# Four buffers for split weight units instead of six, and ten raw buffers instead of six

**Profile.** One profiled execution on the slowest core, in us unless ns is written; L12 is line 12 of the kernel. 1 busy time (PEld: TensorE's weight loads), 2 busy tenths in 40 slices (PEclk: granted clock), 3 DMA queues, 4 the chain that ended last, 5 costly groups with the idle time before them and its releaser, 6 DMA issues.

```text
span 784.0 us, 7443 instructions; the slowest of 8 cores (774.5 to 784.0 us)
## 1 busy us (share of the span) xinstructions
PE 673.1 (86%) x3083; PEld 349.2 (45%) x3083; DVE 212.2 (27%) x338; ACT 141.7 (18%) x189; POOL 5.1 (1%) x13
## 2 busy tenths in 40 slices
PE   7999999999999999999768767777676766778976
PEld 6886788888776666543112112121121111114523
DVE  6935976973433112140000000000000000001313
ACT  6813436453031111110000000000000000001201
POOL 0100000000000000000000000000000000000000
PEclk9999999999999999999999999999999999999999
DMA  8951185586389999999999999999999999999992
GB/s 240 324 173 55 54 261 157 172 264 193 107 245 326 341 315 324 318 339 319 335 336 325 334 326 328 328 322 343 320 340 333 323 338 315 332 334 322 336 316 82
DMA packets 63648, 219.43 MB, mean 280 GB/s; under 512 B 9080, under 2 KB 9336, under 8 KB 63616
## 3 DMA queue, kind: packets, MB, share of 16 engines
q1 hardware_dynamic: 63616, 218.98, 86.3%
HBM read 218.42 MB, written 0.52 MB: 279 GB/s over the span
## 4 chain that ended last, share of the span: by engine, by line
DMA 48%; PE 47%; DVE 3%; SPq 1%; issue 1%; ACT 0%; DVEq 0%; ACTq 0%
DMA raw_x<-stream 25%; DMA raw_w<-stream 15%; PE psB L506 9%; PE psA L405 7%; PE psA L406 7%; PE psA L407 7%; PE psA L506 3%; DMA ky<-stream 3%; DMA scratch<-stream 3%; DMA raw_k<-stream 2%; PE psB L405 2%; PE psB L406 2%; PE psB L407 2%; PE psA L521 2%; PE psA L631 1%; DVE ky L1011 1%
## 5 line engine op out<-in xcount | busy, mean ns | idle before, releaser
L1261 DVE SCALAR_TENSOR_TENSOR hr<-psA,rowp 128x256 f32<-128x256 f32 x16 | 6.8, 425 | 330.1 <-PE psA L521 330.1
L954 DVE TENSOR_TENSOR wl<-raw,wh 128x1024 fp32r<-128x1024 f32 x60 | 71.1, 1220 | 28.1 <-ACT wh L748 27.5
L748 ACT ACTIVATE wh<-raw 128x1024 fp32r<-128x1024 f32 x60 | 62.3, 1055 | 68.8 <-DMA raw<-stream 39.8
L903 ACT ACTIVATE hs<-psA 128x512 f32<-128x512 f32 x16 | 9.6, 598 | 339.8 <-PE psA L506 339.8
L506 PE MATMUL psA<-raw_x,zf 128*64 128x512 f32 x152 | 41.9, 635 | 16.9 <-DMA raw_x<-stream 16.9
L506 PE MATMUL psB<-raw_w,hr 128*64 128x512 f32 x164 | 43.5, 614 | 13.6 <-DMA raw_w<-stream 13.5
L506 PE MATMUL psB<-raw_x,hr 128*64 128x512 f32 x164 | 43.2, 613 | 13.0 <-DMA raw_x<-stream 12.9
L405 PE MATMUL psA<-xx,wh 128*128 128x512 f32 x128 | 50.9, 398 | 3.3 <-DVE wl L954 3.3
L506 PE MATMUL psA<-raw_w,zf 128*64 128x512 f32 x160 | 41.3, 611 | 12.5 <-DMA raw_w<-stream 12.3
L405 PE MATMUL psA<-wh,xx 128*128 128x512 f32 x128 | 51.5, 403 | 0.0
L407 PE MATMUL psA<-xx,wl 128*128 128x512 f32 x128 | 50.9, 397 | 0.0
(11 more groups left out here) (233 smaller groups left out, 806.7 us busy)
## 6 DMA issues: line engine op xcount, KB each, us to landing
raw<-stream SPq DMA_DIRECT2D x126, 512.0 KB, 11.1
raw_x<-stream SPq DMA_DIRECT2D x112, 512.0 KB, 18.9
raw_w<-stream SPq DMA_DIRECT2D x88, 512.0 KB, 19.1
raw_k<-stream SPq DMA_DIRECT2D x39, 512.0 KB, 18.9
raw_n<-stream SPq DMA_DIRECT2D x21, 512.0 KB, 19.5
scratch<-stream SPq DMA_DIRECT2D x14, 512.0 KB, 19.6
xin<-x_t SPq DMA_DIRECT2D x8, 512.0 KB, 13.6
ky<-stream SPq DMA_DIRECT2D x7, 512.0 KB, 19.6
```

The lines of the kernel that those rows point to most:

```text
L748: act.activation(hi_of(u), raw_of(u), ACT.Copy).then_inc(hi_ready, 1)
L903: act.activation(hs[:, c % 2, :], psA[:, S * (c % 2):S * (c % 2 + 1)], ACT.Copy).then_inc(hs_ready, 1)
L954: dve.tensor_tensor(lo_of(u), raw_of(u), hi_of(u).bitcast(F32), ALU.subtract).then_inc(low_ready, 1)
L1261: link(dve.scalar_tensor_tensor(out=r, in0=hidden_tile(c), scalar=0.0, in1=over_tiles(rowp[:, 1, :], NT), op0=ALU.max, op1=ALU.mult))
```

**Old kernel.**

| | us |
|---|---|
| median of 2 runs | 785.92 (785.48 to 786.36) |
| the profiled execution: its time | 785.75 |
| its span on the slowest core | 784.0 (all cores 774.5 to 784.0) |
| TensorE busy | 673.1 (86%) |
| VectorE busy | 212.2 (27%) |
| ScalarE busy | 141.7 (18%) |
| read from memory by a core | 218.42 MB, mean 279 GB/s |

**Computes.**

```python
D_MODEL = 2048; SEQ = 512; CHUNK = 64; D_FF = 8192      # everything is float32
def reference(x, p, ...):
    xn = rms_norm(h, g_mix_pre)
    proj = xn @ w_in                                  # 2048 x 5136
    q, k, v, o, gi, gf, u = jnp.split(proj, SPLITS, axis=-1)
    qk = silu(causal_depthwise_conv(concat([q, k]), w_qk_conv))
    cell = mlstm_chunkwise(q, k, v, log_i, log_f)     # 8 heads of 128, stabilised
    h_ml = sigmoid(o) * rms_norm(cell, g_mlstm)
    h_pool = multiscale_pool(u, w_pool, pool_scale)   # windows 2, 4, 8, 16
    mix = concat([h_ml, h_pool]) @ w_out
    h = h + rms_norm(mix, g_mix_post)
    ff = square(relu(rms_norm(h, g_ff_pre) @ w_ff1)) @ w_ff2
    h = h + rms_norm(ff, g_ff_post)
    gate = sigmoid(rms_norm(h, g_ple_gate) @ w_ple_gate)
    e = p @ w_ple_proj
    return h + rms_norm(e * gate, g_ple_post)
```

**Patch.**

`wh` and `wl` have four slots instead of six, which frees 16 KB of each partition; `raw` has ten instead of six. `raw_w`, which lies over `wh` and `wl`, has eight slots instead of twelve, so that the ring stays at 41. `LEAD_START`, which is `WS - 1`, goes from 5 to 3 with it: ScalarE and VectorE split up to three units ahead instead of five. With `RAW` above eight, all of the first eight units are issued between the eight parts of the input, where before it was six, and the loop goes on from unit 8.

```diff
-RAW, RAW_K, RAW_N, RAW_X, RAW_M, RAW_W = 6, 4, 3, 13, 3, 12
-WS = 6
+RAW, RAW_K, RAW_N, RAW_X, RAW_M, RAW_W = 10, 4, 3, 13, 3, 8
+WS = 4
 WARM = 16
 WARM_START = 20
 LEAD_START = WS - 1
@@ sync engine
                 if j < RAW:
                     load(j)
             ...
-            for u in range(RAW, UNITS):
+            for u in range(KT // 2, UNITS):
```

**Forecast.** TensorE was taken to bound the kernel up to about 293 us, then the full DMA engines. 785.9 us + 20 for TensorE's later arrival at `v1` - 5 for early slots = about 800 us; likeliest 799, range 786 to 807.

**After the run.** Run time went up by 3.0%.

The changed kernel takes 810.06 us (median of 9 runs, 808.1 to 811.61). The ratio to the kernel before, measured beside it, is 1.0303, with a 95% interval of 1.0284 to 1.0322: slower by 3.0%. The forecast was 799 us with a range up to 807; direction and place were right, the size was not. Here and in the experiments a median is over all executions of a kernel, while a ratio leaves out those in which the cores of one half of the chip ran at a lower clock and ended later. The profiled execution took 810.94 us, with spans from 797.9 to 809.2 us.

The account below looks back on a forecast made before the run.

Parts of the forecast that it names:

- What bounds the kernel: Whole kernel: TensorE bounds it to about 293 us, then DMA at 329 GB/s; stream landed near 225 us sets the end.
- Where the loss comes from: Before `v1`: VectorE's other work comes in pieces longer than three units' lead (4.2 us), so TensorE waits for unsplit units.
- four early slots: Stream between 190 and 210 us: up to four more units land while DMA stands idle, up to 6.4 us, counted as 5.
- The idle time: TensorE up to `v1`: stalls of 5.8, 8 and 3.7 us and about 3 in smaller places, about 20 us later.
- the unit behind the pooling sums: `v0 7`: wanted by TensorE at 209.8 us, but the pooling sums end at 212.2; 3.7 us idle with its split.
- the one behind the q rows and a k convolution: `v0 1`: wanted at 151 us, but VectorE works on q and k until 155.8 and only then splits; some 5.8 us idle.
- What the idle time does to the clock: Matmuls before `v1`: each priced at 0.225 us, from 89 in 20 us; no term for a lower clock.
- Some stalls will overlap waits that exist already: TensorE's stalls before `v1`: some were to overlap existing waits, so the likeliest time was put at 799 us, not about 800.
- The gain: Stream before DMA fills up: four slots worth up to 6.4 us, about one unit less for the shorter lead, counted 5.
- The rival, short stalls and 780 us: Stalls before `v1` shorter as data lies ready, early units count in full: 785.9 - 6 = 780 us; no separate chance.

**Why the prediction was right in its mechanism and 11 us short of the time.**

**What bounds the kernel: right.** The forecast had the end set by how much of the weight stream had landed when the DMA engines became full. Behind that point the pace is the same in both kernels, 329 and 330 GB/s at a DMA share of 1.00; the changed kernel only gets there later. At 340 us a core had read 71.0 MB instead of 79.0, and 8.0 MB at 329 GB/s are 24.3 us, as much as the kernel lost (24.1 us).

**Where the loss comes from: right.** The main cause of the 3.0% is the shorter lead of the splits: VectorE's other work comes in pieces longer than three units, and TensorE, which works through the units it has and then finds the next one unsplit, waits. With the lead alone cut from five to three, six split buffers and six raw slots left as they were, the kernel took 815.11 us, a ratio of 1.0394; the whole change with its four early slots held back, timed beside it, had 1.0377. On cores 0 to 5, which were slowed less than the other two in those runs, the way from the scaling of the gates (early in the split stage) to the first difference of the pooling inputs (in `v1`, near its end), called the two marks below, took 181.2 us with the lead alone, 181.1 in the changed kernel and 153.4 before. With the four split buffers of the change, but one more unit split right behind each wait and two more between the gate rows, TensorE's waits for `wl`, the low parts that VectorE writes, fell from 23.0 to 6.7 us and the ratio to 1.0053. So the number of buffers is not the main cause either.

**The idle time: right within 2 us.** The forecast put 3.7 us on the unit behind the pooling sums (3.68 us measured), 5.8 us on the one behind the q rows and a k convolution (5.49 us), and 20 us on the way to `v1` in all. With matmuls of constants in the idle stretches, which hold the clock up while VectorE delivers at the same places, that way took 175.2 us against 153.4 us before: 21.8 us, in which anything that the constants took beyond the gaps is included. In the changed kernel itself the waits grew by 18.5 us, less than that because part of each gap was used up by slower matmuls.

**What the idle time does to the clock: missed. This is the step that failed.** The forecast reckoned every matmul at 0.225 us, a price taken from a stretch at a granted clock of 1.00, and put nothing on what the gaps do to it. After a wait the clock was at 0.50, the lower of its two levels (1.2 instead of 2.4 GHz): from 88 to 96 us after idle stretches of 3.07 and 1.56 us, and from 168 to 172 us after one of 5.49 us, with 11 matmuls done in 4 us instead of 19. TensorE's busy time between the two marks rose from 152.6 to 161.9 us for the same 693 matmuls, and the way to `v1` grew by 27.9 us, not 20. Beside one another on one chip, the changed kernel took 809.97 us and the one with constant matmuls in the gaps 804.07 us; the way between the marks took 180.8 and 175.2 us. So the low clock cost 5.6 us, less than the 9.3 us of slower work: behind the gate rows VectorE set the pace (two units 3.89 us apart on every core, however long TensorE waited between them), and there a slower TensorE only waited less. The Trainium skill, "TensorE: Matmul & The Clock Gate", section "What's actually happening", says that the array's clock is gated to 1.2 GHz when TensorE has been idle and passes in full once it has been busy; these rows agree, with 0.50 behind the idle stretches and 1.00 where constants filled them. A term for this belonged in the sum as soon as idle stretches of several microseconds were forecast.

**"Some stalls will overlap waits that exist already": wrong.** The forecast's sum is 785.9 + 20 - 5 = 800.9; it was written as about 800 and the likeliest time set at 799, 1.9 us under the sum. Before the change TensorE's waits for `wl` between the two marks came to 0.9 us, so there was next to nothing to overlap.

**Behind the mark in `v1`: missed.** The forecast's costs end there. Two more waits for `wl` followed (0.98 and 1.41 us on the slowest core, 2.4 us on every core, none before), and the product that ends the heads came 29.4 us later (332.7 against 303.3 us) where the mark had come 27.0 us later.

**The gain: right.** The forecast gave the four early slots 6.4 us, took off about one unit for the shorter lead and counted 5 us. When VectorE reaches its first difference of the pooling inputs, the mark in `v1`, 40.0 MB of the stream had landed before the change and 41.6 MB after it, in the mean of the cores: 3.0 units or 4.7 us. With the lead alone it was 39.5 MB, one unit less than before; with the whole change but four of the ten slots held back to the end of the split units it was 39.5 MB too, four units less than with them.

**The sum put right with what was measured:** 785.9 + 22 for the idle time + 6 for the clock + 2 for the waits behind the mark - 5 for the stream's head start - 1 by which the gate rows came earlier in the profiled run = 810 us, against 810.06 us measured. It is added up after the fact, and its close agreement is in part luck, since each term is rounded to a microsecond. The rival, short stalls and 780 us, failed at the stalls: they had their full length.

**What to carry to other kernels.**

A split or conversion that runs ahead of the matmuls must be ahead by more work than the longest piece the converting engine does between two such splits; count it in microseconds of the consumer, not in buffers, and where buffers are few, refill as soon as one is free instead of before the next wait. When a forecast has TensorE idle for several microseconds, price the stretch behind it at the lower clock too, as far as TensorE itself sets the pace there: here 5.6 of 9.3 us were paid. In a kernel whose second half is bound by a stream, a delay in the first half is paid at the end, less what the stream gains meanwhile, when the stream's buffers are freed by the delayed engine: here 29.4 us of delay at the end of the heads, about 5 us of head start, 24.1 us of time.

**What the runs showed of the hardware that was not expected.**

A busy TensorE at half speed counts as fully busy: 4.00 of 4.00 us with 11 matmuls at a clock of 0.50, and 4.00 of 4.00 us with 19 at 1.00. Its busy total rose from 673.1 to 681.1 us for the same 3083 matmuls, while its waits for `wl` grew from 3.9 to 23.0 us.

On one chip, four different kernels showed a granted clock of 0.81 in stretches with no idle time ahead of them. Every core had some of them: of the 168 windows of 4 us between 100 and 772 us, cores 0 to 5 had 3 to 12 at 0.80 to 0.82, cores 6 and 7 had 21 to 27 and were the last two to end in each kernel. On another chip the profiles of two kernels have at most two such windows on any core, but in one of six executions of the kernel with constant matmuls cores 6 and 7 had mean clocks of 0.960 and 0.956 there as well and ended at 820.0 us, the other six by 802.6 us. So it is not a matter of the one chip alone. What decides it stays open.
